# Attention units on TensorE: the first transposed probability block of a unit moved between the first two score pairs of the next one

### What does this kernel compute?

```python
s_loc = jnp.einsum('bnqkgd,bnjkd->bnkgqj', qb, kw)
s_loc = jnp.where(valid[None, :, None, None], s_loc, NEG_INF)
s_ctx = jnp.einsum('bnqkgd,bckd->bnkgqc', qb, kc)
m = jnp.maximum(jnp.maximum(s_loc.max(-1), s_ctx.max(-1)), sink_l)
p_loc = jnp.exp(s_loc - m[..., None])
p_ctx = jnp.exp(s_ctx - m[..., None])
denom = p_loc.sum(-1) + p_ctx.sum(-1) + jnp.exp(sink_l - m)
o = jnp.einsum('bnkgqj,bnjkd->bnkgqd', p_loc, vw) + jnp.einsum('bnkgqc,bckd->bnkgqd', p_ctx, vc)
o = o / denom[..., None]
```

### What does the change do?

`flip` of block 0 is issued between `score` of head 0 and `score` of head 1; blocks 1 and 2 stay behind the score of head 1. `flip` itself, with its waits, is unchanged, and so are the other engines' programs.

```diff
             def attention(n, kh, u, before):
                 score(n, kh, u, 0)
+                if before:
+                    flip(*before, 0)
                 score(n, kh, u, 1)
                 if before:
-                    for j in range(3):
+                    for j in (1, 2):
                         flip(*before, j)
                 else:
                     weights(W_S4)
```

### What does the profiler show before the change?

How to read it: one execution, slowest core, us unless ns; L and a number is a source line. 1 busy time by engine, 2 the same in 40 slices (tenths; PEclk the granted TensorE clock), 3 DMA queues, 4 the chain that set the end, 5 groups by cost and what they waited for, 6 DMA issues and landing times.

```text
span 1757.6 us, 23347 instructions
## 1 busy us (share of the span) xinstructions
PE 1730.5 (98%) x8382; PEld 1435.0 (82%) x8382; DVE 1217.1 (69%) x1386; ACT 775.6 (44%) x1017; POOL 546.5 (31%) x262
## 2 busy tenths in 40 slices
PE   7999999999999999999999999999999999999998
PEld 5897888877788888888888877888888888888887
DVE  7989767778316588867355399999999898424425
ACT  6358778788000288840011245444444444202205
POOL 1037766665436576635557600000000000000000
PEclk9999999999999999999999999999999999999999
DMA  9231111111453200056217312222212214533112
GB/s 372 77 114 46 52 52 51 52 61 43 158 197 102 81 17 0 1 187 239 100 60 263 117 51 96 86 94 84 95 72 84 87 74 162 204 107 127 54 37 96
DMA packets 56149, 177.98 MB, mean 101 GB/s; under 512 B 11794, under 2 KB 12178, under 8 KB 55444
## 3 DMA queue, kind: packets, MB, share of 16 engines
q1 hardware_dynamic: 46964, 148.27, 23.9%
q10 hardware_dynamic: 9120, 28.84, 4.9%
HBM read 140.39 MB, written 31.46 MB: 98 GB/s over the span
## 4 chain that ended last, share of the span: by engine, by line
PE 83%; DVE 6%; ACT 2%; issue 1%; ACTq 0%; DVEq 0%
PE acc L922 18%; PE acc L923 18%; PE acc L924 18%; PE gp L922 8%; PE gp L923 8%; PE gp L924 8%; PE gp L1072 2%; PE acc L1250 1%; ACT sr L1503 1%; DVE T_lo L2706 0%; PE gp L1225 0%; PE gp L1223 0%; PE gp L1224 0%; DVE prob L2453 0%; DVE pt_lo L2503 0%
## 5 line engine op out<-in xcount | busy, mean ns | idle before, releaser
L922 PE MATMUL acc<-hx_hi,whi_both 128*128 128x512 f32 x656 | 257.9, 393 | 0.8 <-DVE hx_lo L2213 0.4
L923 PE MATMUL acc<-hx_lo,whi_both 128*128 128x512 f32 x656 | 255.5, 389 | 0.0
L924 PE MATMUL acc<-hx_hi,wlo_both 128*128 128x512 f32 x656 | 255.3, 389 | 0.0
L731 POOL TENSOR_TENSOR whi_both<-wst,ones 128x1024 fp32r<-128x1024 f32 x56 | 150.8, 2692 | 252.8 <-PE acc L924 224.2
L733 POOL TENSOR_TENSOR wlo_both<-wst,whi_both 128x1024 fp32r<-128x1024 f32 x56 | 175.6, 3136 | 4.4
L922 PEld LDWEIGHTS acc<-hx_hi,whi_both 128*128 128x128 f32 x656 | 123.1, 188 | 31.5 <-issue 4.2
L924 PEld LDWEIGHTS acc<-hx_hi,wlo_both 128*128 128x128 f32 x656 | 123.1, 188 | 25.9
L923 PEld LDWEIGHTS acc<-hx_lo,whi_both 128*128 128x128 f32 x656 | 123.2, 188 | 24.6
L1503 ACT ACTIVATE dn_hi<-wst 128x768 fp32r<-128x768 f32 x32 | 26.9, 844 | 182.1 <-PE acc L924 121.2
L922 PE MATMUL acc<-T_hi,fac_hi 128*128 128x512 f32 x264 | 102.8, 389 | 0.4 <-DVE fac_lo L2745 0.4
L924 PE MATMUL acc<-T_hi,fac_lo 128*128 128x512 f32 x264 | 102.7, 389 | 0.0
(11 more groups left out here) (404 smaller groups left out, 4676.8 us busy)
## 6 DMA issues: line engine op xcount, KB each, us to landing
wst<-in_w_in SPq DMA_DIRECT2D x43, 512.0 KB, 3.5
wst<-in_w_up SPq DMA_DIRECT2D x26, 512.0 KB, 4.2
wg<-in_mod_rest ACTq DMA_DIRECT2D x24, 512.0 KB, 5.5
ffn_row_scratch<-ca SPq DMA_DIRECT2D x24, 512.0 KB, 2.6
wst<-in_w_down SPq DMA_DIRECT2D x32, 384.0 KB, 3.1
g_in<-ffn_row_scratch SPq DMA_DIRECT2D x24, 512.0 KB, 7.0
wup<-in_w_up SPq DMA_DIRECT2D x22, 512.0 KB, 4.0
wmod<-in_mod_first SPq DMA_DIRECT2D x16, 512.0 KB, 15.3
```

Source lines behind the costliest of these rows:

```text
L731: nc.gpsimd.tensor_tensor(whi[s][:, 0:kc, :], wst[s][:, 0:kc, :], ones_of(kc), mult).then_inc(S["w_hi"], 1)
L922: mm(out_ap, w_h, x_h, start=first, stop=False)
L923: mm(out_ap, w_h, x_l, start=False, stop=False)
L924: return mm(out_ap, w_l, x_h, start=False, stop=last)
```

### What were the times without the change?

| | us |
|---|---|
| median of three runs | 1759.34 |
| lowest and highest | 1759.27, 1759.91 |
| the profiled execution's own time | 1759.46 |
| its span, first to last instruction | 1757.6 |

### Faster or slower?

New time over old: 1.0054, so slower.

| | before | with the change |
|---|---|---|
| median of 5 runs (us) | 1759.70 | 1769.26 |
| lowest and highest | 1759.27, 1759.91 | 1768.82, 1769.29 |
| profiled execution, its time | 1759.46 | 1768.93 |
| its span | 1757.6 | 1767.1 |

The ratio is 1.0054, with a 95% interval of 1.0043 to 1.0064: the change makes the kernel 9.6 us slower (1769.26 - 1759.70). The forecast was 1769.6 us, from 1766.0 to 1773.0.

A forecast was written before the change was run, and what follows sets the result against it. TensorE's stream, busy 1730.5 of 1757.6 us, was taken as the bound. Twelve steps at 0.78 us (9.4 us) plus 0.9 us for units 14 and 15 gave 10.3 us more: 1769.6 us, range 1766.0 to 1773.0 us.

The forecast's parts named there:

- The exposed wait: TensorE stands 0.72 us before block 0's transposes, until 0.14 us after GpSimd's normalisation ends, no longer covered by head 1's score.
- the bounds: Release of the transposes could be 0.11 us earlier or 0.17 us later in 14 steps: 1768.1 to 1772.0 us.
- Splitting the transposes: On TensorE, block 0's four transposes take 0.41 us after the wait, the eight left 0.80 us.
- The loop: From one normalisation to the next in an inner unit: 10.16 us against 9.38, so 0.78 us more per step.
- the two branches: Head 2's maxima follow its score or low block 0; the score, at 661.95 against about 661.7, was said to decide.
- the rival in which head 1's matmuls pass the waiting transposes: On TensorE, head 1's score runs ahead of the held transposes, giving the no change time; no separate chance stated.
- Paid in each step: The next step finds the same lag, so 0.78 us recurs in units 2 to 13: 9.4 us.
- No gain from the early block: Block 0's high copy on ScalarE stands behind head 0's exponential, so its earlier transposes gain nothing.
- faster: Rival: normalisations are in time and TensorE's pt_lo waits shrink, 1749.5 us or likelier 1754.4 us; chance 0.03.
- no change: Rival: VectorE's 0.59 us idling before low block 0 absorbs the wait, paid once, 1760.1 us; chance 0.09 including partial recurrence.
- a slower one by ScalarE's lag: Rival: later head 1 holds ScalarE, high blocks 3 and 4 come late, TensorE waits more for pt_lo, 1774.8 us; chance 0.08.
- The condition of the first: The rival of a gain needs the three normalisations to end 0.58 us earlier than read, before 657.72.

The follow-up runs named there:

- e1: Changed kernel, but block 0's transposes read the identity matrix and the three normalisation waits stand ahead of block 1's transposes: 1759.47 us, ratio 0.9999.
- e2: Changed kernel, with all three blocks' transposes between the scores of head 0 and head 1: 1779.8 us, ratio 1.0114.
- e9: Changed kernel, with the transposes of blocks 1 and 2 moved behind head 2's score: 1767.02 us, ratio 1.0041.
- e4: Changed kernel, with the new order only in the inner loop's ten steps and the old order in units 1, 2, 3, 14, 15: 1767.48 us, ratio 1.0044.
- e3: Kernel before, with block 0's transposes left behind head 1's score and blocks 1 and 2 moved behind head 2's: 1758.62 us, ratio 0.9995.
- e10: Kernel before, with only blocks 1 and 2 moved behind head 2's score, repeated on another chip: 1758.47 us, ratio 0.9993.
- e5: Changed kernel, with the transposes' three waits listed as VectorE, ScalarE, GpSimd: 1769.05 us, ratio 1.0052.
- e8: Changed kernel, with head 2's normalisation done by VectorE instead of GpSimd: 1767.2 us, ratio 1.0043.
- e6: Changed kernel, with GpSimd's normalisation cut into two instructions of 256 and 384 columns: 1771.69 us, ratio 1.0067.

### Why was the prediction right, point by point?

- *The exposed wait, 0.72 us a step*: 14 new waits for the normalised probabilities, and with them gone (e1) the whole cost is gone. Read from the starts of the matmuls as the prediction did, the wait is 0.67 and 0.81 us in turn in the loop. Behind GpSimd's end stand 0.11 and 0.25 us in turn in the loop, and 0.14 in units 3 and 14, where VectorE's normalisation ends last (630.78 and 742.34 against 628.99 + 1.65 and 740.55 + 1.65). The 0.14 us that was taken from one row of unit 14 is right there and 0.04 us short on the loop's average; both lie inside the bounds. The Trainium skill (GPSIMD Engine Reference, Instruction dispatch) says that a wait on GpSimd's semaphore is held until the data has landed; GpSimd's end was taken as that moment, and not the next instruction's start 0.03 us earlier. No run here tells the two apart.
- *Splitting the transposes*: four until the next matmul take 0.38 and 0.39 us (0.41 was taken), eight 0.79 to 0.80 (0.80).
- *The loop*: 10.16 us by the sum, 10.15 measured; 0.77 us a step against the 0.78 of the forecast. That it is so near is in part luck, since the 0.04 us missing at the release and the 0.03 us too many at the four transposes nearly cancel. e2 and e9 moved the two branches apart, and each time the one decided that the sum gives.
- *The order of the matmuls*: the rival in which head 1's matmuls pass the waiting transposes did not come. In all 14 steps head 1's score stands behind them, by 0.38 or 0.39 us. The Trainium skill (PSUM — Partial Sum Buffer, Engine vs sequencer instructions) says that matmuls keep program order; the trace agrees.
- *Paid in each step*: e4, ten steps 7.8 us.
- *No gain from the early block*: e1 is no faster than the kernel before, and low block 0's wait for its high block only shrinks.
- *What was mis-sized* is the count ahead of and behind the loop's steps. Units 2 to 4 cost 0.60, 0.65 and 0.74 us instead of 0.78 each, since I gave them the loop's value and did not read their own rows; unit 13 costs 0.87. Units 14 and 15 cost 0.32 and 0.33 instead of 0.44: head 1's maxima start 0.43 us behind their score and not 0.48, and low block 0 follows them after 0.94 us and not 1.02. The 1.02 us counted the 0.08 us in which VectorE reads out the accumulator, and low block 0 starts together with that row. Unit 1 costs 0.17 us more between the normalisations instead of nothing, but this step differs by 0.42 us between e3 and e10, which are one kernel. Together the sum is 10.3 us where the stretch shows 9.8 and the medians 9.6. The forecast of 1769.6 us came nearer to 1769.26 us than its sum did to 9.6, by chance: it started from a median before of 1759.34 us, and the one beside the changed kernel is 1759.70 us.
- *The rivals*: faster, no change and a slower one by ScalarE's lag did not come. TensorE's waits for pt_lo, which the first would have removed and the last raised, were 6.7 and 2.0 us against 7.1 and 2.7. The condition of the first was set too easy: with the 0.14 us of the release the normalisations would have had to end 0.72 us earlier, not 0.58.

### What carries over to other kernels?

Before work is moved ahead of other work in an in-order stream, its waits are moved with it: compare when they are released with where the work would then start, and price whatever stands behind it through the whole loop, to the next release of the same wait, instead of by the idle time alone. An early producer is worth nothing if its consumer's own stream isn't there yet; here the copy stood behind an exponential. Moving the later pieces back, behind work that someone waits for, was the move that could gain here: 1.0 and 1.1 us in the medians of e3 and e10, which the intervals do not yet settle.

### What did the runs show of the hardware that was not expected?

The distance from the end of the last of three awaited instructions to the waiting transposes depends on the order of the waits in the source: 0.11 and 0.25 us in turn with one order, 0.14 and 0.14 us with another (e5), with GpSimd released last in all of them. Behind ScalarE, released last in e8, it is 0.06 and 0.10 us. And the engine that a profile names for such a wait need not be the one that ended it (ScalarE in e6, while the transposes followed GpSimd's end).

A GpSimd multiplication of 640 columns cut in two takes 1.66 us instead of 1.51 in the loop, where 0.4 us more had been estimated from rows of other instructions. In units 2 and 13 the same cut makes it 1.65 us instead of 1.25, while VectorE's normalisation beside it falls from 1.65 to 1.01 us. Uncut, that normalisation takes 0.55 us where it starts 0.15 us ahead of GpSimd's and 1.65 us where it starts 0.04 or 0.05 us ahead (units 2 and 13). So the two times change together here, and the price of the cut is that of its place; the cause was not tested.
